# Attention value products between the next head's scores, and the first part of x loaded ahead of the weights

**Profiler page.** How to read it: one execution, slowest core, us unless ns; L and a number is a source line. 1 busy time by engine, 2 the same in 40 slices (tenths; PEclk the granted TensorE clock), 3 DMA queues, 4 the chain that set the end, 5 groups by cost and what they waited for, 6 DMA issues and landing times.

```text
span 1770.2 us, 21092 instructions
## 1 busy us (share of the span) xinstructions
PE 1712.2 (97%) x8525; PEld 1424.0 (80%) x8525; DVE 682.3 (39%) x1122; ACT 593.9 (34%) x893; POOL 709.8 (40%) x386
## 2 busy tenths in 40 slices
PE   7999999998999999999999999988999999999998
PEld 6888888897888788769888888887756988888887
DVE  3121211368686783346221121265785532111122
ACT  4222222265535453236222222255454422122210
POOL 3443444446553343114544444333141344344442
PEclk9999999998999999999999999998999999999999
DMA  6333243333221444212433233341111243333322
GB/s 192 100 96 96 68 123 96 95 96 94 62 60 48 119 119 131 60 48 66 114 95 96 81 110 96 89 119 49 48 36 36 60 119 96 97 89 110 98 84 72
DMA packets 302826, 157.66 MB, mean 89 GB/s; under 512 B 5145, under 2 KB 301194, under 8 KB 302730
## 3 DMA queue, kind: packets, MB, share of 16 engines
q1 hardware_dynamic: 302730, 156.32, 30.9%
HBM read 154.20 MB, written 2.10 MB: 88 GB/s over the span
## 4 chain that ended last, share of the span: by engine, by line
PE 85%; DVE 7%; ACT 4%; issue 2%; POOL 1%; DMA 0%; SPq 0%; DVEq 0%; ACTq 0%; POOLq 0%
PE bank L433 21%; PE bank L434 21%; PE bank L437 20%; PE bank L480 2%; PE bank L481 2%; PE bank L485 2%; PE bank L2031 2%; PE bank L2028 2%; PE bank L2027 2%; PE bank L2397 1%; PE bank L460 1%; PE bank L466 1%; PE bank L461 1%; PE bank L2183 1%; ACT res L899 1%
## 5 line engine op out<-in xcount | busy, mean ns | idle before, releaser
L398 POOL TENSOR_TENSOR wlo<-wraw,whi 128x1024 fp32r<-128x1024 f32 (+1 forms) x256 | 608.0, 2389 | 921.5 <-ACT whi L393 921.5
L433 PE MATMUL bank<-ahi,whi 128*128 128x512 f32 x1312 | 516.5, 394 | 0.0
L434 PE MATMUL bank<-alo,whi 128*128 128x512 f32 x1312 | 512.2, 390 | 0.0
L393 ACT CAST whi<-wraw 128x1024 fp32r<-128x1024 f32 (+1 forms) x286 | 285.9, 1026 | 264.0 <-PE bank L437 182.0
L437 PE MATMUL bank<-ahi,wlo 128*128 128x512 f32 x1312 | 324.0, 389 | 0.0
L433 PEld LDWEIGHTS bank<-ahi,whi 128*128 128x128 f32 x1312 | 247.7, 189 | 52.5 <-issue 1.5
L434 PEld LDWEIGHTS bank<-alo,whi 128*128 128x128 f32 x1312 | 247.3, 188 | 52.3 <-issue 1.4
L437 PEld LDWEIGHTS bank<-ahi,wlo 128*128 128x128 f32 x1312 | 246.3, 188 | 51.1
L1366 DVE SCALAR_TENSOR_TENSOR hval<-gate,bank 128x512 f32<-128x512 f32 x66 | 45.4, 688 | 554.3 <-PE bank L437 543.5
L859 ACT ACTIVATE gate<-bank 128x512 f32<-128x512 f32 x66 | 39.5, 598 | 511.7 <-PE bank L437 506.1
L1375 DVE SCALAR_TENSOR_TENSOR res<-res,bank 128x512 f32<-128x512 f32 x80 | 54.1, 685 | 259.7 <-PE bank L437 181.9
(11 more groups left out here) (306 smaller groups left out, 2259.7 us busy)
## 6 DMA issues: line engine op xcount, KB each, us to landing
wraw<-in_ffn_w_gate SPq DMA_DIRECT2D x44, 512.0 KB, 3.8
wraw<-in_ffn_w_up SPq DMA_DIRECT2D x44, 512.0 KB, 3.8
wraw<-in_w_in SPq DMA_DIRECT2D x34, 512.0 KB, 3.9
wraw<-in_ffn_w_down SPq DMA_DIRECT2D x32, 512.0 KB, 4.0
wraw<-in_w_gate SPq DMA_DIRECT2D x22, 512.0 KB, 3.8
wraw<-in_w_up SPq DMA_DIRECT2D x22, 512.0 KB, 3.8
wraw<-in_w_out SPq DMA_DIRECT2D x16, 512.0 KB, 4.5
wraw<-in_w_down SPq DMA_DIRECT2D x16, 512.0 KB, 4.1
```

The costliest lines, as they stand in the source:

```text
L393: eng.copy(whi[:, b % 4, 0:n], wraw[:, b % RAW, 0:n]).then_inc(hi_ready, 1)
L398: eng.tensor_tensor(wlo[:, b % RAW, 0:n], wraw[:, b % RAW, 0:n], whi[:, b % 4, 0:n], ALU.subtract).then_inc(LO[b][0], 1)
L433: eng.matmul(o, w, xhi[:, k, :], start=(k == 0), stop=False)
L434: eng.matmul(o, w, xlo[:, k, :], start=False, stop=False)
```

**Timings so far.**

| what | value |
|---|---|
| median of 3 runs | 1771.22 us (1770.75 to 1771.34) |
| profiled execution, own time | 1772.05 us |
| span of the profile | 1770.2 us |
| TensorE busy in the span | 1712.2 us (97%) |
| TensorE share of the chain that ended last | 85% |
| mean granted TensorE clock | 0.988 of full speed |
| TensorE busy, 1292 to 1300 us | 8.00 of 8.00 us, clock 0.79 |
| TensorE busy, 1308 to 1316 us | 8.00 of 8.00 us, clock 1.00 |
| VectorE busy, 1308 to 1316 us | 6.52 of 8.00 us |
| ScalarE busy, 1308 to 1316 us | 4.95 of 8.00 us |

**Computes.**

```python
# first block, first step
h = x
swiglu = (silu(h @ w_gate) * (h @ w_up)) @ w_down
...
# second block: 8 query heads on 2 key/value heads, head width 64
q = axial_rope(rmsnorm(q, q_g), ang_row, ang_col)
k = axial_rope(rmsnorm(k, k_g), ang_row, ang_col)
s = einsum('bqkgd,bskd->bkgqs', q, k) * HEAD_DIM ** -0.5
p = softmax(s, axis=-1)
o = einsum('bkgqs,bskd->bqkgd', p, v)
```

**Change tried.** Two pieces of order are changed, and no instruction is added or removed. At the start the first of the four parts of x is issued ahead of the first two weight blocks. In the attention, two of the four value products of head h-1 move to stand behind the first and the second score product of head h+1, ahead of the first transposes; the third moves ahead of the fourth score product, and the fourth stays last.

```diff
             xv = A["x"][0].rearrange("(n p) d -> p n d", p=P)
-            for j in range(2):
-                load_block(sp, phases["f1_up0"], j)
             for part in range(4):
                 at = slice(part * D // 4, (part + 1) * D // 4)
                 sp.dma_start(xin[:, :, at], xv[:, :, at]).then_inc(s_x[part], 16)
+                if part == 0:
+                    for j in range(2):
+                        load_block(sp, phases["f1_up0"], j)
             for j in range(2, 4):
                 load_block(sp, phases["f1_up0"], j)
...
             for h in range(QH):
                 self_scores(h + 1, 0)
+                self_attend(h - 1, 0)
                 self_scores(h + 1, 1)
+                self_attend(h - 1, 1)
                 self_turn(h, 0)
                 self_turn(h, 1)
                 self_scores(h + 1, 2)
-                self_attend(h - 1, 0)
-                self_attend(h - 1, 1)
+                self_attend(h - 1, 2)
                 self_scores(h + 1, 3)
                 self_turn(h, 2)
                 self_turn(h, 3)
-                self_attend(h - 1, 2)
                 self_attend(h - 1, 3)
```

**After the run.** About level: a run takes 0.5% more time than it did.

| what | before | after |
|---|---|---|
| median (5 runs each) | 1771.22 us (1768.44 to 1772.77) | 1779.20 us (1777.40 to 1780.10) |
| ratio after to before | | 1.005, 95% interval 1.0039 to 1.0062 |
| span of the profile | 1770.2 us | 1776.5 us |
| profiled execution, own time | 1772.05 us | 1778.30 us |
| TensorE busy in the span | 1712.2 us | 1716.5 us |

The kernel is 8.0 us slower by the medians. The same instructions are run, and VectorE and ScalarE are busy as before. In the profiled pair the difference is 6.3 us, and 5.7 us of it lie in the attention; the mean granted clock was 0.988 in the profile before and 0.991 in the one after, which may be why the pair shows less than the medians do.

What follows compares the result with a forecast made beforehand. TensorE was taken to set the pace at both changed places. Start 0.3, turns 1.2 and waits 1.9 and 0.5 summed to +3.9 us, a little hidden: 1774.9 us, range 1771.3 to 1778.0.

Steps and rivals of the forecast that it cites:

- a little hidden: Whole kernel: a little of the summed +3.9 us was expected to be hidden, giving 1774.9 us.
- The turns: Attention: score product directly behind value products takes 0.43 us, not 0.23; three such places per head, not two: +1.2 us.
- The waits: Attention: value products at the head's start wait for copies of transposed probabilities; head 1's +1.9 us, head 6 to 7 +0.5.
- no idle time was filled: Attention, head 0: copies end at 1291.06, beside 1291.37 when TensorE resumes anyway, so no idle time is filled.
- The start: Kernel start: x's first part lands earlier but both weight blocks behind it; 0.3 us gained against 0.6 lost: +0.3 us.
- the low clock: Kernel start: after a pause between transposes, TensorE likely runs its first multiplications at low clock; 0.6 us lost.

**Why the prediction was wrong.**

The forecast was 1774.9 us, +3.7, from a sum of 0.3 us at the start, 1.2 for turns (a product of one kind directly behind one of another), 1.9 and 0.5 for two waits: 3.9, less a little hidden. Measured was 1779.2, +8.0. The direction was right; the term for the turns was mis-sized most of all, and a loss at the end of the attention had no term.

**The main cause** of the measured outcome is the attention's order: with it alone the kernel took 1777.12 us against 1769.24. Apart from waits of 1.1 and 3.5 us in heads 0 and 1, which the new order doesn't fill, TensorE was busy there almost without a break, so little could be gained, and the new order makes each head 0.64 us longer by turns alone (9.21 against 8.57 us). In two heads TensorE also waits for copies. The table follows both traces from first score to first score:

| stretch | before | after | difference |
|---|---|---|---|
| head 0 | 6.40 | 5.21 | -1.19 |
| head 1 | 13.08 | 13.62 | +0.54 |
| head 2 | 8.28 | 10.30 | +2.02 |
| heads 3 to 5 | 25.71 | 27.65 | +1.94 |
| heads 6, 7 and the last value products | 16.59 | 18.96 | +2.37 |
| sum | 70.06 | 75.74 | +5.68 |

Head 0 has the same order in both; its difference is the clock (eight transposes 1.97 us before, 1.09 after). The sum comes out as 0.64 for each of heads 1 to 6 (3.8), 2.1 for the two waits, 1.0 for head 7 and the last value products, less the 1.2 of head 0.

**The turns: forecast +1.2 us, measured 0.64 us in each of heads 3 to 5, about +3.8 for heads 1 to 6 (an estimate from these).** This step failed. It counted only the score product behind value products (0.43 instead of 0.23 us), one more per head. (It also read two such places per head before and three after; in the heads behind a pool product there are one and two. The difference, and so the sum, is the same.) But the chain prices three things: that score, +0.20; four value products alone at 1.00 instead of two pairs at 1.86, +0.28; the first transposes now directly behind a value product, 1.02 instead of 0.87, +0.15. Together 0.63, as measured. With as many turns but the first value product in its old place the kernel took 1773.8 us against 1769.24, with heads of 9.22 us and no wait for copies. The kernel before already had the price of going over to a value product in its rows (from eight transposes to a value product 0.96 us, to a score 0.79); it was not carried over.

Which turns cost can be read from TensorE's weight loads, timeline after:

```profile
1309.45 0.30 PEld L2421 LDWEIGHTS bank<-su,poolw 128*128 128x128 f32 x2 [0.81 <-issue]
1309.99 0.19 PEld L2337 LDWEIGHTS bank<-khi,sst 128*128 128x128 f32 x1 [0.24 <-issue]
...
1311.97 0.19 PEld L2337 LDWEIGHTS bank<-khi,sst 128*128 128x128 f32 x1 [0.81 <-issue]
1312.08 0.19 PEld L2338 LDWEIGHTS bank<-klo,sst 128*128 128x128 f32 x1
1312.63 0.19 PEld L2398 LDWEIGHTS bank<-psT,sv 128*64 128x64 f32 x2 [0.36 <-issue]
1313.64 0.86 PEld L2386 LDWEIGHTS bank<-mats,ps 128*128 128x128 f32 x8 [0.81 <-issue]
```

The load at 1312.08 runs 0.24 us ahead of its product (1312.32), inside the score pair. The loads at 1309.45, 1311.97 and 1313.64, behind value products, begin only when those are at their end, after 0.81 us of idle: there the load is in the open. A value product has 64 weight columns, the other products 128. The score behind the pool product, which is fp32 like the value products but has 128 columns, takes 0.23 us (1310.58) and its load begins as the pool product's last pass does. Scores and transposes follow each other at the usual price too. So in this trace only the turns to and from 64-column weights cost; no run changes the width by itself. The Trainium skill's page "TensorE: Matmul & The Clock Gate" (section "Step-by-step: what each phase is for") says that the engine pulls weight loads ahead of matmuls under way where the row groups don't conflict or the load goes to the background buffer. Inside the score pairs the trace agrees; behind the value products no load runs ahead.

**The end of the attention: no term, about +1.0 us.** From the end of the wait in head 7 to the end of the last value product TensorE took 8.42 us before and 9.39 after. Before, two passes of head 7's first value product ran at the same time as the two of head 6's last one, so that twelve passes took 4.44 us; after, ten take 4.44 us. At 0.43 us a pass this is 0.86 of the 0.97 us. Before, head 7's copies ended at 1346.63 us, ahead of the start of head 6's last product (1346.8). After, they ended at 1352.92, when both its passes had started (1352.18 and 1352.66), since only one value product, not two, stands behind the last transposes.

**The waits: forecast +1.9 us in head 2 and +0.5 in head 7, measured 1.35 and 0.72** (0.88 where 0.16 was waited). These steps were right in mechanism and close in size: the head's first value product needs the last copy of the transposed probabilities, which comes behind the last score, its maximum and its exponential. One reading in them was wrong: beside the slow normalising GpSimd was computing the sums for the pool products; it had last split weights up to 1282.2 us. In the kernel before, normalising took 0.73 to 1.33 us from 1286 us until GpSimd was done at 1305.2, and 0.49 after that. How dear the waits can be shows the order with two value products ahead of everything: 11.8 us of waits and 1784.11 us. In head 1 TensorE waited 3.67 us where it had waited 3.52: no idle time was filled, as forecast.

**The start: forecast +0.3 us, 2.8 us in the trace, not resolved in the time.** Two things failed. First, the third tile's transposes were taken to run once x was there; in program order they stand behind the waits for both blocks' remainders, so TensorE stood idle 4.54 us after the first eight. Second, the low clock was priced at 0.6 us. Products 0.43 us apart, twice the usual 0.23, ran from 12.7 to 17.4 us; before, only from 11.8 to 12.6. Of the 2.8 us, 0.95 is the later first product and the rest the low clock: with the pause filled by 28 spare transposes the first product came at the same time, but the third weight block at 25.7 instead of 27.9 us. With the loads' order alone the kernel took 1770.85 us against 1769.24, ratio 1.0005 (0.9996 to 1.0014). Its profile stays 2.2 to 2.5 us behind that of the filled one to the end, so nothing of the delay is given back between these two; against the profile before it is gone by 686 us, but that one lost 2.8 us of its own between 413 and 739 us. The Trainium skill's page "TensorE: Matmul & The Clock Gate" (section "What's actually happening") has 1.2 GHz for an idle or cold array and 2.4 GHz for a busy one; the spacings of 0.43 and 0.23 us are in about that ratio.

The two parts add up: +0.9 us (0.0005 of 1769) and +7.8 (0.0044) against 0.005, +8.9, for both.

**What to carry to other kernels.**

Where TensorE is busy without a break, an order can only be priced by its turns: read from the chain what each kind of product costs behind each other kind, and count all of them, not the dearest. Not every turn costs. Here only those to and from the value products did, so it is these that belong together. Look also at where products run at the same time before, since a new order can part them. Move a consumer ahead only after following its last input (score, maximum, exponential, copy) to its end. A load that comes earlier was worth nothing here to an engine whose next instruction waited for something else, and the early burst followed by a pause left the real work at the low clock.

**What the runs showed of the hardware.**

- A weight load isn't hidden where 64-column weights (the value products, fp32, 512 columns streamed) meet 128-column ones: 0.81 us of idle on the load side behind a value product, 0.20 us more for the score behind it, 0.15 for eight transposes, and 0.14 for the first pass of a value product (1.00 us alone against 0.43 for each further pass). Between fp32 and fp32r products of 128 columns there is no such price (0.23 us for a score behind a pool product).
- Two value products that write different halves of the partitions ran at the same time, pass by pass (starts 1346.78 and 1346.80, 1347.23 and 1347.23 us), so that twelve passes took the 4.44 us of ten. No run tries to pair more of them.
- After the pause of 4.5 to 4.7 us at the start the low clock lasted until 17.4 us in one profile and until 16.7 us in another, longer than the 0.8 us of products at it before, though TensorE was busy from 11.65 us on. The trace's first record of the clock is its rise to full speed, at 17.5 us in the kernel after and at 12.6 us in the kernel before. Ahead of it nothing is recorded, and the view of stretches reads 1.00 all the same; only the spacing of the products shows the low clock there:

```profile
13.00:14.00 1.00, 1.00 (x4) 0.81 (x3) 0.12 (x1) 0.85 (x2) 0.00 (x0) 1.00 1.20 290
...
15.00:16.00 1.00, 1.00 (x6) 0.90 (x5) 0.00 (x0) 0.00 (x0) 0.00 (x0) 1.00 1.19 288
```

These are the busy times of TensorE, its weight loads, VectorE, ScalarE and GpSimd from 13 to 14 and from 15 to 16 us in the kernel after, then the granted clock, the DMA share and GB/s.
